# Order of the opening loads, and group 0 normalized in place, in a two-layer hybrid encoder kernel

**Trace summary.** The page is one execution under the profiler, slowest core; times in us unless marked ns, Lnnn a source line. Parts: engine busy times, 40 slices in busy tenths (PEclk is TensorE's granted clock), DMA queues, the critical chain, the costliest instruction groups (busy, mean ns, idle before and its releaser), DMA issues.

```text
span 2593.2 us, 46735 instructions; the slowest of 8 cores (2587.6 to 2593.2 us)
## 1 busy us (share of the span) xinstructions
PE 2463.9 (95%) x17944; PEld 1297.6 (50%) x17944; DVE 1034.5 (40%) x1815; ACT 916.7 (35%) x1198; POOL 297.8 (11%) x356
## 2 busy tenths in 40 slices
PE   3899999999999999999989899998999999999998
PEld 1456666744444444444435566676444444444443
DVE  1664434334445323132265444333444462322326
ACT  2466675542224310101143576645222261011012
POOL 3411010000002100100130100000000120000002
PEclk8999999999999999999999999999999999999999
DMA  9315322212224643333432111121222522222213
GB/s 206 63 17 81 59 38 64 32 19 37 37 43 122 91 72 49 67 68 62 90 115 31 17 19 27 22 64 20 37 37 37 108 71 42 41 41 41 41 25 130
DMA packets 66535, 148.36 MB, mean 57 GB/s; under 512 B 6592, under 2 KB 19456, under 8 KB 64272
## 3 DMA queue, kind: packets, MB, share of 16 engines
q0 software_dynamic: 55712, 99.76, 24.9%
q1 hardware_dynamic: 10608, 45.61, 5.2%
HBM read 228.12 MB, written 16.97 MB: 95 GB/s over the span
## 4 chain that ended last, share of the span: by engine, by line
PE 86%; DVE 5%; DMA 3%; issue 3%; ACT 1%; POOL 1%; DVEq 0%; POOLq 0%; ACTq 0%
PE ps L680 74%; PE ps L679 12%; DMA sb_WS<-win 1%; DMA sb_WS<-wada 1%; DVE sb_W L1023 1%; DVE sb_W L1021 1%; DVE sb_RCP L1080 1%; DVE sb_OTM L1086 1%; ACT sb_PT L930 1%; POOL sb_W L1160 0%; DVE sb_XT L988 0%; DVE sb_TMPF L997 0%; DVE sb_RCP L1076 0%; ACT sb_HT L908 0%; DVE sb_XT L1124 0%
## 5 line engine op out<-in xcount | busy, mean ns | idle before, releaser
L680 PE MATMUL ps<-sb_HT,sb_WS 128*128 128x512 bf16 (+1 forms) x5760 | 1334.5, 381 | 41.6 <-DMA sb_WS<-win 11.5
L680 PEld LDWEIGHTS ps<-sb_HT,sb_WS 128*128 128x128 bf16 (+1 forms) x5760 | 551.3, 98 | 694.8 <-issue 74.6
L930 ACT ACTIVATE sb_PT<-ps 128x1024 bf16<-128x1024 f32 x454 | 463.9, 1024 | 338.8 <-PE ps L679 331.2
L680 PE MATMUL ps<-sb_W,sb_WS 128*128 128x512 bf16 x1920 | 418.0, 379 | 0.6 <-DVE sb_W L1131 0.6
L955 ACT ACTIVATE sb_TMPF<-ps 128x512 f32<-128x512 f32 x176 | 104.7, 597 | 696.0 <-PE ps L680 696.0
L1131 DVE TENSOR_TENSOR sb_W<-ps,sb_TMPF 128x512 bf16<-128x512 f32 x176 | 121.4, 691 | 484.5 <-PE ps L680 471.8
L680 PEld LDWEIGHTS ps<-sb_W,sb_WS 128*128 128x128 bf16 x1920 | 187.5, 98 | 226.7 <-issue 1.6
L679 PE MATMUL ps<-sb_W 128*128 128x512 bf16 (+3 forms) x1212 | 295.1, 333 | 0.0
L1124 DVE SCALAR_TENSOR_TENSOR sb_XT<-ps,sb_modT,sb_XT 128x512 f32<-128x512 f32 x256 | 186.4, 748 | 154.2 <-PE ps L680 153.6
L949 ACT ACTIVATE sb_TMPF<-ps 128x512 f32<-128x512 f32 x192 | 114.6, 597 | 376.1 <-PE ps L680 372.7
L679 PEld LDWEIGHTS ps<-sb_W,sb_PT 128*128 128x128 bf16 x3792 | 174.4, 97 | 94.0 <-issue 37.0
(11 more groups left out here) (76 smaller groups left out, 1308.3 us busy)
## 6 DMA issues: line engine op xcount, KB each, us to landing
sb_WS<-wada POOLq DMA_DIRECT2D x48, 512.0 KB, 9.3
sb_WS<-wfi POOLq DMA_DIRECT2D x44, 512.0 KB, 6.4
sb_WS<-wmg POOLq DMA_DIRECT2D x48, 384.0 KB, 5.4
sb_XT<-x SPq DMA_DIRECT2D x8, 2048.0 KB, 18.1
sb_WS<-win POOLq DMA_DIRECT2D x60, 256.0 KB, 4.7
sb_WS<-wfo POOLq DMA_DIRECT2D x24, 512.0 KB, 6.1
xs<-sb_XT SPq DMA_DIRECT2D x4, 2048.0 KB, 7.2
sb_XT<-xs SPq DMA_DIRECT2D x4, 2048.0 KB, 17.5
```

The costliest lines, as they stand in the source:

```text
L680: return e.matmul(o, lhsT=l_, rhs=r_, start=st, stop=sp)
L930: i = e.activation(out=PTF[:, pp * 1024:(pp + 1) * 1024], in_=PSA[:, base * GS:(base + 2) * GS], func=AF.Exp)
```

**Timings so far.**

| | before |
|---|---|
| median of 3 runs | 2594.17 us |
| profiled execution, its time | 2594.98 us |
| profiled execution, span of the slowest core | 2593.2 us |
| spans of the 8 cores | 2587.6 to 2593.2 us |
| TensorE busy | 2463.9 us (95%) |
| VectorE, ScalarE, GpSimd busy | 1034.5, 916.7, 297.8 us |
| issues of x | 8, of 2048.0 KB each |
| issues of `wada`, `win` | 512.0 KB and 256.0 KB each, as written |

**Computes.**

```python
def reference(x, c, norm_mix_g, norm_ffn_g, w_ada, b_ada, w_in, ...):
    cond = jax.nn.silu(c)                                                   # (B, D)
    for l in range(DEPTH):
        mod = jnp.einsum('bd,de->be', cond, w_ada[l]) + b_ada[l]            # (B, 6D)
        sh_m, sc_m, g_m, sh_f, sc_f, g_f = jnp.split(mod, 6, axis=-1)
        h = modulate(rms_norm(x, norm_mix_g[l]), sh_m, sc_m)
        x = x + g_m[:, None, :] * hybrid_mixer(h, w_in[l], ...)
        h = modulate(rms_norm(x, norm_ffn_g[l]), sh_f, sc_f)
        x = x + g_f[:, None, :] * swiglu(h, w_ffn_in[l], w_ffn_out[l])
    return rms_norm(x, final_norm_g)
```

**Change tried.** The eight scalings of group 0 become eight products by `rs`, in place in `sb_XT`, on VectorE, which do not need the modulation vectors; multiplication by the scale and addition of the shift then go to ScalarE and VectorE in turn, chunk by chunk. GpSimd issues the first weight loads ahead of the three memsets. The constants are issued after all of x. x of groups 1, 2 and 3 is issued in two halves each, when units 6, 11 and 13 have landed (units 0 to 7 are of `w_ada`, 8 to 13 of `w_in`); before, all three waited for unit 7.

```diff
--- before.py
+++ after.py
@@ -44,6 +44,9 @@
 Scale = namedtuple("Scale", "nn which l g c on tn last")
 ProjF = namedtuple("ProjF", "key u g h bank bn")
 ProjV = namedtuple("ProjV", "key u g q bank bn")
+Pre = namedtuple("Pre", "nn g c")
+Mod = namedtuple("Mod", "nn g c on")
+Consts = namedtuple("Consts", "x")
 Keep = namedtuple("Keep", "key l stage s p i g bank bn")
 Vectors = namedtuple("Vectors", "x")
 LoadX = namedtuple("LoadX", "l g after")
@@ -437,18 +440,23 @@
         return prev
 
     def whole(self):
-        self.put(ZeroA(0, None))
         sq = self.squares("m", 0, 0, "act")
         for jb in range(8):
             self.ada(0, jb)
+            if jb == 0:
+                self.put(ZeroA(0, None))
             if jb == 2:
                 self.sums(sq)
-            if jb == 7:
-                self.after_unit = len(self.units) - 1
-                for g in range(1, NG):
-                    self.put(LoadX(0, g, "start"))
+                for c in range(NCH):
+                    self.put(Pre(sq[0], 0, c))
+
+        self.release = {1: 6, 2: 11, 3: 13}
+        for g in range(1, NG):
+            self.put(LoadX(0, g, "start"))
+        self.put(Consts(0))
         pro = self.a_begin(0)
-        self.scales(sq, pool=True)
+        for c in range(NCH):
+            self.put(Mod(sq[0], 0, c, "act" if c % 2 == 0 else "dve"))
         for g in range(NG):
             if g + 1 < NG:
                 sq = self.squares("m", 0, g + 1)
@@ -627,6 +635,7 @@
     s_small = signal("small_in", 16)
     s_const = signal("const_in", 16)
     s_x = [signal("x_in%d" % g, 16) for g in range(NG)]
+    s_xh = [signal("x_half%d" % g, 16) for g in range(NG)]
     s_xs = [signal("x_kept%d" % g, 16) for g in range(NG)]
     s_unit = [signal("unit_in%d" % i, 16) for i in range(NS)]
     s_aug = [signal("aug_in%d" % i, 16) for i in range(2)]
@@ -644,6 +653,8 @@
     s_ssq = signal("sumsq")
     s_rs = signal("rs")
     s_scd = signal("scaled_dve")
+    s_pre = signal("scaled_in_place")
+    s_htd = signal("ht_dve")
     s_scp = signal("scaled_pool")
     s_ht = signal("ht")
     s_proj = signal("proj")
@@ -908,6 +919,12 @@
                 e.activation(out=HT[:, it.c, sl(it.g)], in_=TMPF[:, ti, :], func=AF.Identity,
                              bias=modT[:, it.l, b + it.c:b + it.c + 1], scale=sc).then_inc(
                     *s_ht.up(("ht", it.which, it.l, it.g, it.c), ("tmp read", it.tn)))
+            elif t is Mod and it.on == "act":
+                w.wait_ge("mod", "m", 0)
+                w.wait_ge("pre", it.nn, it.c)
+                e.activation(out=HT[:, it.c, sl(it.g)], in_=XT[it.g][:, it.c, :], func=AF.Identity,
+                             bias=modT[:, 0, it.c:it.c + 1], scale=gsc[:, 0, it.c:it.c + 1]).then_inc(
+                    *s_ht.up(("ht", "m", 0, it.g, it.c)))
             elif t is Vectors:
                 w.wait_ge("const")
                 e.activation(out=expsink[:, :], in_=sinkb[:, :], func=AF.Exp).then_inc(*s_vec.up(("expsink",)))
@@ -998,6 +1015,16 @@
                                            scalar=gsc[:, it.l, a + it.c:a + it.c + 1], in1=RS[:, it.g % 2, :],
                                            op0=ALU.mult, op1=ALU.mult).then_inc(
                         *s_scd.up(("scaled", it.nn, it.c), ("rs read dve", it.nn)))
+            elif t is Pre:
+                w.wait_ge("rs", it.nn)
+                e.tensor_tensor(out=XT[it.g][:, it.c, :], in0=XT[it.g][:, it.c, :], in1=RS[:, it.g % 2, :],
+                                op=ALU.mult).then_inc(*s_pre.up(("pre", it.nn, it.c), ("rs read dve", it.nn)))
+            elif t is Mod and it.on == "dve":
+                w.wait_ge("mod", "m", 0)
+                w.wait_ge("pre", it.nn, it.c)
+                e.tensor_scalar(out=HT[:, it.c, sl(it.g)], in0=XT[it.g][:, it.c, :], scalar1=gsc[:, 0, it.c:it.c + 1],
+                                scalar2=modT[:, 0, it.c:it.c + 1], op0=ALU.mult, op1=ALU.add).then_inc(
+                    *s_htd.up(("ht", "m", 0, it.g, it.c)))
             elif t is Keep:
                 w.wait_ge("proj", it.key)
                 ps = PS[it.bank]
@@ -1183,19 +1210,21 @@
 
         load(s_small, ("small",), (cT[:, :], cT_d[:, :]), (gmix[:, :], gmix_d[:, :]), (bada[:, :], bada_d[:, :]))
         e.dma_start(out=XTf[0], in_=x_d[0]).then_inc(*s_x[0].up(*[("xt", "m", 0, 0, c) for c in range(NCH)]))
-        load(s_const, ("const",),
-             (sinkb[:, :], sinks_d[:, :]), (bfor[:, :], bfor_d[:, :]),
-             (gffn[:, :], gffn_d[:, :]), (gfin[:, :], gfin_d[:, :]), (rlast[:, :], rlast_d[:, :]),
-             (identb[:, :], identb_d[:, :]), (trimask[:, :], trimask_d[:, :]),
-             (alibi[:, :, :, :].rearrange("p a h q -> p (a h q)"), alibi_d[:, :]),
-             (mask0[:, :], mask0_d[:, :]), (mask4[:, :], mask4_d[:, :]))
         for it in work.items:
             t = type(it)
-            if t is LoadX:
+            if t is Consts:
+                load(s_const, ("const",),
+                     (sinkb[:, :], sinks_d[:, :]), (bfor[:, :], bfor_d[:, :]),
+                     (gffn[:, :], gffn_d[:, :]), (gfin[:, :], gfin_d[:, :]), (rlast[:, :], rlast_d[:, :]),
+                     (identb[:, :], identb_d[:, :]), (trimask[:, :], trimask_d[:, :]),
+                     (alibi[:, :, :, :].rearrange("p a h q -> p (a h q)"), alibi_d[:, :]),
+                     (mask0[:, :], mask0_d[:, :]), (mask4[:, :], mask4_d[:, :]))
+            elif t is LoadX:
                 if it.after == "start":
-                    w.wait_ge("unit", work.after_unit)
-                    e.dma_start(out=XTf[it.g], in_=x_d[it.g]).then_inc(
-                        *s_x[it.g].up(*[("xt", "m", 0, it.g, c) for c in range(NCH)]))
+                    w.wait_ge("unit", work.release[it.g])
+                    for s_half, h in ((s_x[it.g], 0), (s_xh[it.g], 1)):
+                        e.dma_start(out=XTf[it.g][:, h * 2048:(h + 1) * 2048], in_=x_d[it.g][:, h * 2048:(h + 1) * 2048]).then_inc(
+                            *s_half.up(*[("xt", "m", 0, it.g, c) for c in range(4 * h, 4 * h + 4)]))
                     continue
                 if it.after == "cum":
                     w.wait_ge("cum out", it.l)
```

**Estimate beforehand.** Transfers bind the opening: some 3.5 MB off the last projection load's path, about 14 us, less perhaps 3, lands it near 60 us. Counting 10 us in all, it forecast 2584 us, 8 in 10 between 2577 and 2591.

**Effect.** Run time stayed within half a per cent, down by 0.38%.

| | before | after |
|---|---|---|
| median of 7 runs each | 2595.35 us | 2584.42 us |
| ratio, with its 95% interval | | 0.9962 (0.9951 to 0.9974) |
| span of the slowest core in the trace | 2593.2 us | 2583.1 us |

The change makes the kernel faster by 0.38%, between 0.26% and 0.49%: about 10 us of 2594.

A forecast was written before the change was run, and what follows sets the result against it.

The forecast's parts named there:

- The opening is bound by transfers: Opening: transfers bind, not arithmetic; waits run through a 20.71 us ada load, then a 27.16 us input-projection load to 71.36.
- About 3.5 MB leave the path of the last projection load: Opening: about 2 MB of group 3, half of group 2 and the constants no longer precede that load, about 14 us.
- less 3 given back: Opening: group 1 of x, released one ada load earlier, shares the engines with the eighth, costing perhaps 3 us.
- The rate in this sum: Opening: 6.2 MB or so moved between 44 and 69 us, used to turn some 3.5 MB into about 14 us.
- The eighth ada load suffers from x of group 1: Opening: group 1 of x, released one ada load earlier, shares the DMA engines with the eighth, perhaps 3 us lost.
- the way to a slower end that the prediction named: Opening: group 1 of x takes most DMA engines from the eighth ada load; first product slips some 8 us, time 2600 us.
- Modulation by two engines brings the first product 2 us closer to the modulation vectors: Group 0: normalized ahead of the modulation vectors, then modulated by two engines; 3.2 us to the first product becomes about 1.2.
- The ada loads start at about 1 us instead of 5.43: Start of the opening: the change issues the ada weight loads at about 1 us instead of 5.43.
- The constants count as 0.7 MB among 3.5: Opening: 0.7 MB of constants moves behind x, part of some 3.5 MB no longer ahead of the last projection load.
- Group 1 is ready near 65 instead of 72 us: Group 1 in the opening: squares near 49 instead of 58.05, group ready near 65 instead of 72 us, everything behind slides.
- 10 us reach the end: Whole kernel: 10 us gained in all; behind 107 us TensorE is the bound and the shift is kept.

**Why the prediction was right.**

The prediction was that the time falls by some 10 us to 2584 us; it fell to 2584.4 (2583.6 by the undisturbed runs). The main cause is the order of the transfers in an opening that they bind: the last projection load of branch A landed at 53.8 us instead of 71.8 (moments without a core are medians of the 8 cores of one execution). Two parts of the change make the gain, each about half. First, x of groups 2 and 3 no longer flows beside the weights of branch A: with x of groups 1 to 3 whole and together again the kernel took 2588.9 us instead of 2583.6, and the first score product, with which the opening ends, came at 111.1 us instead of 104.8. That kernel also issued the constants 15 us earlier, since they follow x on the same queue, so a part of its loss may be theirs; but the staged x alone, put into the kernel before, brought its first score product from 115.2 to 110.1 us and its time from 2593.4 to 2590.0. Second, 0.7 MB of constants no longer stands ahead of the ada weights, the units of `w_ada`: with the constants alone put back behind group 0 of x the kernel took 2590.0 us in a single run, and the first score product came at 110.9 us. The other two parts bring nothing that can be measured: with group 0 scaled as before the time was 2584.3 us, with the memsets ahead of the loads again 2583.5 us in a single run.

Point by point:

- *The opening is bound by transfers.* Right. The DMA engines are full to 44 us in both kernels (share 1.07 from 20 to 44 us) and idle from 72 us. The longest wait of the chain before was one projection load of 27.16 us, to 71.36; after the change the chain's projection load, the third unit, lands at 49.97. The Trainium skill (DMA: Bandwidth & Descriptors, Issuing engines are not separate DMA queues) says that DMAs started by ScalarE, SyncE or GpSimd run on the same 16 DMA engines and interleave. The traces agree: with x whole and together, weight units issued by GpSimd were waited for 3.06, 1.92 and 5.08 us while SyncE's x flowed.
- *About 3.5 MB leave the path of the last projection load, worth 14 us, less 3 given back: it lands at about 60 us instead of 71.4.* Right in kind, too small in size: it landed at 53.8 us instead of 71.8, 18 us earlier and not 11. The rate in this sum was also off: from 44 to 69 us the kernel before moved 284 GB/s, which is 7.1 MB and not 6.2, so 3.5 MB are 12 us by that rate. The runs give the two parts: the staged x alone, in the kernel before, moved the landing by 13.3 us (71.8 to 58.5), and the constants alone, in the changed kernel, by 4.3 (58.1 to 53.8). TensorE came to this unit only at 56.9 us, without a wait for it, where it had been 72.0: 15 us.
- *The eighth ada load suffers from x of group 1.* Wrong, harmlessly. In the changed kernel it was used 3.15 us after the seventh (35.85 and 39.00 us), and the third had come 3.18 us after the second with no x beside them. What x delayed was the weights behind it: TensorE waited 3.41 us for the third projection unit, which it did not have to wait for where x was issued 3 us later, whole. So the way to a slower end that the prediction named, a first product 8 us later and 2600 us, did not open.
- *Modulation by two engines brings the first product 2 us closer to the modulation vectors.* Right as a duration: from the scale vector to the first product it took 1.28 us (39.94 to 41.22) where it had taken 3.50 (44.03 to 47.53). But it is off the path: done the old way, the first product came 2.1 us later and the end stayed, since TensorE waits for the third projection unit anyway.
- *The ada loads start at about 1 us instead of 5.43.* Right (1.56), and the first ada product came 6 us earlier for it, but the eighth did not: the engines were full with x of group 0 in these microseconds (DMA share 0.90 and 0.96 from 4 to 8 us on one core without and with the early start). Time on a full resource is not won by asking for it earlier.
- *The constants count as 0.7 MB among 3.5.* Undersized. At the 6.2 MB in 25 us that the prediction took, they are 2.8 us; measured, they move the eighth ada product by 3.9 us (38.6 to 42.5), the last unit of group 0 by 5.3 (56.9 to 62.2) and the first score by 6.1. Why it grows on the way the runs do not show; with memsets and constants both put back it was 5.2.
- *Group 1 is ready near 65 instead of 72 us, and 10 us reach the end.* Right in both numbers, but the prediction does not say how 7 us become 10, so that the second is so close is in part luck. The squares of group 1 began at 46.90 and 51.45 us where the prediction had 49, and the modulated group was complete at 64.7 us instead of 71.7. On the slowest core x was not what it waited for last: its squares were done at 53.5 us, and TensorE came to their sum at 55.34, behind the products with the third and fourth projection units, so the norm too hung on the third unit's landing. The last unit of group 1 then started 9.8 us earlier (75.8 instead of 85.6), because before, TensorE reached group 1 only behind the late last unit of group 0 (at 74.86 us on the slowest core, with its input complete at 72.1), and now takes its chunks as they come, from 61.57 us on. Another 0.7 us goes with the clock: from the last unit of group 1 to that of group 2 a core took 15.9 to 16.0 us where the granted clock of TensorE stayed at 1.00 (2.4 GHz), and 17.3 to 17.6 where it fell towards the half level (1.2 GHz) behind the wait for group 2 (mean 0.79 from 88 to 96 us on the slowest core before, after 2.62 us of wait); that was so on four of the eight cores before and on one after, and why on these is not shown. So 10.4 us are left at the first score product, and behind it little changed: 2473.8 us to the end against 2475.1.

Not separated: whether the halves of x matter beside the times at which they are issued. That was not tried.

**What to carry to other kernels.**

In this opening, with the DMA engines full, a load landed by what stood ahead of it and beside it and not by when it was issued. In such a place, write down for each moment what is needed next, and hold back by a wait on an earlier landing all that is needed later, small constants too: here 0.7 MB of them cost as much as the x that flowed beside the weights. Starting a load earlier, or an engine's work faster, gains nothing as long as the same bytes end before the next needed ones; check first which landing the next wait hangs on. And what is won at one landing is paid out only up to the next chain: of 18 us at the landing of the last projection load, 15 were left where TensorE used it and 10 behind the norm of the following group.

**What the hardware showed that was not expected.**

An ada unit, read as 1 MB of f32 and written as 512 KB of bf16, took 3.18 us with no x beside it (products at 19.77 and 22.95 us in the changed kernel); in the stretch from 20 to 36 us the engines moved 169 GB/s at a DMA share of 1.07. From 60 to 72 us, where x and constants flow with no cast, it was 272 GB/s at a share of 0.87. The GB/s count written bytes: over the first 107 us of the kernel before, the profile lists 5.77 MB for GpSimd's queue, which is just eight units of 512 KB and six of 256 KB as written. So 169 GB/s written are 338 GB/s read, and per full share the two stretches come out alike: 316 GB/s read by the casting loads, 313 by the plain ones. As far as these two stretches show, a load that casts to half the size costs by the bytes that it reads, and the GB/s of a stretch make full DMA engines look half idle.
